# A hybrid attention / DeltaNet layer on 8 cores: four relu buffers and other tiles for the norm's parts in the feed-forward, a transposition one step later, and another order of VectorE's sums in a pair

## The chip, the cores and the metric

One Trainium2 chip, all 8 of its cores, one launch. Each core computes a quarter of the rows of one of the two sequences; no core talks to another. The metric is the time of one execution in device microseconds, taken on the slowest core.

## The reference

One layer over x (2, 8192, 1024) in float32:

```python
u = rms_norm(h, mix_norm_gain)
proj = u @ w_in                    # attention q,k,v | delta q,k,v | gate | decay | beta
A = chunked_rel_attention(...)     # 8 heads of 64, own chunk and 8 chunks before it
B = gated_delta_rule(...)          # conv(4)+SiLU, l2 norms, chunks of 64:
                                   #   T = I + strict(K_beta K^T * decay); value = T^-1 v_beta ...
                                   #   per chunk: v_new = val - kc S; o = qd S + att v_new
                                   #   S = S * cd + kt^T v_new
h = h + concat([rms_norm(A), rms_norm(B) * silu(gate)]) @ w_out
h = h + square(relu(rms_norm(h) @ w_ff1)) @ w_ff2
```

## The kernel before

The program of each core has three stages with a barrier between them: the recurrence (`*_deep`, to about 1060 us), the attention with the output projection (`*_att`, to about 1420 us), and the feed-forward (`*_ffn`, to the end). In each stage one function per engine issues that engine's instructions in a fixed order, and semaphores are the only link between the engines. Nothing reorders an engine's instructions: what stands behind a waiting one waits too.

**Recurrence.** 8192 rows are worked on in 64 tiles of 128 (16 superblocks of 512). The loop over `tau` (slots) has 8 steps `st`; `a = 8 * tau + st` numbers the steps. In a slot TensorE works at once on the pre-work of tile `tau - 5` (`pre`), on the state chain of tile `tau - 9` (`chain`) and on two or more projections with their convolutions. Each function walks over the same steps, so two things at the same step are near each other in time, and within a step the order of the `if` lines is the order on the engine. The first 48 tiles build only the state; the last 16 make outputs too (`own`) and take more work a slot.

The inverse of each tile's triangular matrix is built for two tiles at once (a pair p) in 8 levels, two steps apart: levels 0 to 3 in one slot, 4 to 7 in the next (`PAIR`). TensorE's `product` of level 1 to 5 is added into `XY` by VectorE (`level`, L796); the fifth sum is the last of the pair. At level 6 TensorE multiplies `B0t` by `XY` (L432, waits for the fifth sum) and transposes it, and VectorE copies the product to `Pm` (L799). At level 7 TensorE multiplies `Pm` by `XY` (L435), and VectorE copies it to `Yt` (L803). The next slot's chain starts with `Yt` (L367). In the slots of levels 4 to 7 VectorE's chain has `Vn` (L844) at step 2, the state's sum `Sst` (L850) at step 4, and for own tiles the output sum `Odn` (L855) at step 6. In every fourth slot VectorE also does the decays of a superblock (L906 to L913) at step 3, ahead of level 6.

For each superblock the row scale 1/rms of x is computed: ScalarE squares x (L703), GpSimd scales and takes the power (L1004, L1006, step `X_AT`), TensorE transposes the four columns into a row in PSUM bank 7 (L531, step `RB_AT`), ScalarE copies the row (L709), SyncE stores it to HBM (`RST_AT`, L1243) and loads it back to all partitions as `rbc` (`RLD_AT`, L1249), and VectorE multiplies x by it in eight parts (`U_AT`, L875), which the projections (L594) read. On ScalarE the copy stands ahead of the tanh of the same step (L748).

**Feed-forward.** 8 blocks (`ob`) of 256 rows. `mm1(ob)` makes 32 hidden tiles `ft`, 8 matmuls each (L1768), in four PSUM banks; ScalarE takes each through relu into `rz` (L1817), GpSimd squares it into `aT` (L1878). `mm2(ob)` multiplies `aT` by W2 (L1781), 4 x 32 matmuls; VectorE adds the residual (L1858) and SyncE stores. TensorE's order is mm1(0), mm1(1), mm2(0), mm1(2), mm2(1), and so on. The norm of block ob + 1 is computed during mm1(ob): ScalarE squares `hn` into row sums (`square`, L1799), GpSimd takes scale and power (`row_scale`, L1867, L1869), ScalarE and VectorE scale a half each to `nb_` (L1803, L1831), TensorE transposes (`nT_half`, L1753) and ScalarE and VectorE copy to `nT` (L1809, L1837). At the stage's start VectorE also converts the last 17 tiles of W2 (L1846), each loaded by SyncE (L1905) into one of two buffers; behind them on SyncE's queue stand the residual's loads (L1896) and the loads of `hn` (L1889).

Of the kernel before, what the change touches and what calls it, by code (L numbers as in the profile page):

```python
# [9 lines left out]
AF = mybir.ActivationFunctionType  # L10
ALU = mybir.AluOpType
# [9 lines left out]
def build_program(npre, nown):  # L21
# [22 lines left out]
    with root:  # L44
# [95 lines left out]
        with ExitStack() as s1:  # L140
# [130 lines left out]
            for s_ in range(1, NSB):  # L271
                t_ = 32 * (s_ - 1)
                first = s_ == 1
                X_AT[t_ + (15 if first else 7)] = s_
                RB_AT[t_ + (17 if first else 9)] = s_
                RST_AT[t_ + (18 if first else 10)] = s_
                RLD_AT[t_ + (20 if first else 12)] = s_
                for i_, (j_, st_) in enumerate(((2, 6), (2, 7), (3, 1), (3, 2), (3, 3), (3, 4), (3, 5), (3, 6)) if first else
                                               ((2, 1), (2, 4), (2, 5), (2, 6), (3, 1), (3, 4), (3, 5), (3, 6))):
                    U_AT[t_ + 8 * j_ + st_] = (s_, i_)  # L280
# [510 lines left out]
            def dve_deep(e):  # L791
# [166 lines left out]
                for tau in SLOTS:  # L958
                    if tau == 4:
                        e.wait_ge(s_z, 1)  # L960
                    for st in range(8):
                        a = 8 * tau + st
                        if a in PAIR and PAIR[a][1] == 6:
                            level(*PAIR[a])
                        if 0 <= tau - 5 < T:
                            pre(tau - 5, st)
                        if 0 <= tau - 9 < T:
                            chain(tau - 9, st)
                        if st == 1 and TPRE <= tau - 10 < T:
                            cat_dn(tau - 10 - TPRE)  # L970
                        if st == 3 and tau % 4 == 3 and 0 <= tau // 4 < NSB:
                            columns(tau // 4)
                        if st == 3 and tau % 4 == 0 and 0 <= tau // 4 - 1 < NSB:
                            decays(tau // 4 - 1)
                        if a in PAIR and PAIR[a][1] in (0, 1, 2, 3, 4, 5, 7):
                            level(*PAIR[a])
                        if st == 0 and 0 <= tau - 7 < T:
                            keys_values(tau - 7)
                        if a in SILU:
                            silu(SILU[a])  # L980
                        if a in U_AT:
                            u_part(*U_AT[a])
# [727 lines left out]
        with ExitStack() as s2:  # L1710
# [13 lines left out]

            ORDER = [nown - 2] + [ob for ob in range(nown) if ob != nown - 2]
            aT = [SB(s2, f"aT{i}", [128, 32, SBT], BF16) for i in range(2)]
            rz = [SB(s2, f"rz{i}", [128, SBT]) for i in range(2)]
            fss = [SB(s2, f"fss{i}", [128, 4]) for i in range(TT)]
            mhalf = SB(s2, "mhalfF", [128, 1])
            s_wl, s_wc = pair(s2, "Fwl"), sems(s2, "Fwc")[0]  # L1730
# [10 lines left out]
            def pe_ffn(e):  # L1741
# [15 lines left out]
                def mm1(ob):  # L1757
# [2 lines left out]
                        e.wait_ge(s_nTa, ob)  # L1760
                    for ft in range(32):
                        z = 32 * ob + ft
                        if ob == 0 and nown > 1 and ft in (20, 26):
                            nT_half(1, ft // 26)
                        if z >= 4:
                            e.wait_ge(s_rz, z - 3)
                        for kt in range(8):
# [26 lines left out]
            def act_ffn(e):  # L1794
# [16 lines left out]
                for ob in range(nown):  # L1811
                    for ft in range(32):
                        z = 32 * ob + ft
                        e.wait_ge(s_pz, z + 1)
                        if z >= 2:
                            e.wait_ge(s_aT, z - 1)
                        e.activation(out=rz[z % 2][:], in_=ps[z % 4][:, 0:SBT], func=AF.Relu).then_inc(s_rz, 1)  # L1817
                        if ob + 1 < nown:
                            if ft in (6, 10):
                                square(ob + 1, (ft - 6) // 4)  # L1820
                            if ft == 16:
                                nb_scale(ob + 1)
                            if ob == 0 and ft == 28:
                                nT_hi(1)
                    if 0 < ob < nown - 1:
                        nT_hi(ob + 1)
# [1 line left out]
            def dve_ffn(e):  # L1828
# [8 lines left out]
                    e.tensor_copy(out=flat(nT[ob % 2][:, 0:4, :]), in_=ps[6][:].bitcast(BF16)[:, 0:1024]).then_inc(s_nTd, 1)  # L1837

                for w in range(32 - NPRE2):
                    if w == 7 and nown > 1:  # L1840
                        nb_scale(1)
                    if w == 13 and nown > 1:
                        nT_lo(1)
                    e.wait_ge(s_wl[w % 2], 16 * (w // 2 + 1))
                    for h in range(2):
# [14 lines left out]
                                nT_lo(ob + 2)  # L1860

            def pool_ffn(e):
                def row_scale(ob):
                    for tt in range(TT):
                        n = 2 * (ob - 1) + tt
                        e.wait_ge(s_rs, n + 1)
                        e.tensor_scalar(out=fss[tt][:, 1:2], in0=fss[tt][:, 0:1], scalar1=1.0 / D, scalar2=EPS, op0=ALU.mult, op1=ALU.add).then_inc(s_fm, 1)  # L1867
                        e.wait_ge(s_fm, n + 1)
                        e.tensor_tensor(out=fss[tt][:, 2:3], in0=fss[tt][:, 1:2], in1=mhalf[:], op=ALU.pow).then_inc(s_fr, 1)  # L1869

                e.memset(mhalf[:], -0.5)
                for ob in range(nown):
                    for ft in range(32):
                        z = 32 * ob + ft
                        e.wait_ge(s_rz, z + 1)
                        if ob >= 2 and ft == 0:
                            e.wait_ge(s_po, 4 * (ob - 1))
                        e.tensor_tensor(out=aT[ob % 2][:, ft, :], in0=rz[z % 2][:], in1=rz[z % 2][:], op=ALU.mult).then_inc(s_aT, 1)  # L1878
                        if ft == 12 and ob + 1 < nown:
                            row_scale(ob + 1)  # L1880

            def sp_ffn(e):
                def load_norm(ob):
# [136 lines left out]
```

## Time and profile before

| | us |
|---|---|
| median of 3 runs | 1912.16 (1905.42 to 1919.35) |
| profiled execution | 1915.15 |
| its span (core 0, the slowest) | 1913.6 |
| spans of the 8 cores | 1887.3 to 1913.6 |
| TensorE matmul busy | 1623.5 (85%) |
| VectorE / ScalarE / GpSimd busy | 883.0 / 934.8 / 674.0 |
| mean granted TensorE clock, core 0 | 0.947 of full |

Shares of busy time say little by themselves: in the feed-forward TensorE is busy nearly all the time while VectorE hardly works, in the recurrence all four engines are. What an edit is worth is read from the waits of TensorE in its own stage. The ends of matmuls are modelled, so a stop that the view shows is shorter than the time from the last useful start by up to 0.2 us. A row of busy times gives: stretch, its us, busy us and instructions of PE, PEld, DVE, ACT and POOL, the granted clock, the DMA share and GB/s.

### The profile page before, as it was taken

The numbers are of one execution on the slowest core, as the hardware profiler recorded it, in microseconds if no ns is written. First come the engines' busy times: TensorE is split into PE (matmuls) and PEld (weight loads), VectorE is DVE, ScalarE is ACT, GpSimd is POOL, SyncE is SP. The second block draws the span as 40 slices with busy tenths as digits, with TensorE's granted clock in tenths as the row PEclk, the third lists the DMA queues.
The fourth block names the chain that finished last, engine by engine and source line by source line (L and its number), as shares of the span: only waits on it lengthen the run. The fifth ranks groups of instructions, "written<-read, shape, count | busy, mean of one in ns | idle before, by whom it ended". The sixth has DMA issues, their size and how long they took to land. (4 is left out here: it accounts for less than half of the span.)

```text
span 1913.6 us, 52911 instructions; the slowest of 8 cores (1887.3 to 1913.6 us)
## 1 busy us (share of the span) xinstructions
PE 1623.5 (85%) x19060; PEld 985.5 (52%) x19060; DVE 883.0 (46%) x1687; ACT 934.8 (49%) x2008; POOL 674.0 (35%) x1044
## 2 busy tenths in 40 slices
PE   0699989989998898899965678788776999999998
PEld 0255555555555555555554234334345666666673
DVE  2267877777777765667675223333423000000001
ACT  2466766666666665566664364544333233222220
POOL 7324532232222222233397533321124344323340
PEclk9899999999999999999985789999878999999999
DMA  6533332322233321211043333242635011111101
GB/s 200 176 117 129 129 91 69 95 87 78 90 96 110 109 77 60 89 30 46 20 117 122 111 107 136 89 144 100 222 120 188 12 67 56 66 67 35 45 34 66
DMA packets 63052, 181.78 MB, mean 95 GB/s; under 512 B 6672, under 2 KB 7888, under 8 KB 61648
## 3 DMA queue, kind: packets, MB, share of 16 engines
q1 hardware_dynamic: 62800, 178.40, 28.6%
q8 instruction: 161, 2.64, 0.6%
q14 instruction: 91, 0.75, 0.1%
HBM read 156.32 MB, written 22.05 MB: 93 GB/s over the span
## 5 line engine op out<-in xcount | busy, mean ns | idle before, releaser
L594 PE MATMUL ps<-uT,WinD 128*128 128x512 bf16 x1152 | 323.2, 387 | 42.1 <-DVE uT L875 29.8
L1878 POOL TENSOR_TENSOR aT<-rz 128x256 bf16<-128x256 f32 x256 | 159.0, 630 | 260.4 <-ACT rz L1817 258.2
L1768 PE MATMUL ps<-akT,W1a 128*128 128x256 bf16 x1536 | 179.6, 279 | 26.3 <-ACT rz L1817 17.9
L1817 ACT ACTIVATE rz<-ps 128x256 f32<-128x256 f32 x256 | 95.9, 382 | 196.6 <-PE ps L1768 158.5
L1768 PEld LDWEIGHTS ps<-akT,W1a 128*128 128x128 bf16 x1536 | 152.1, 100 | 54.5 <-issue 32.6
L1059 POOL COPY prw<-prw 128x3 bf16<-128x3 bf16 x144 | 35.5, 246 | 404.0 <-PE ps L606 404.0
L648 ACT ACTIVATE ABt<-ps 128x512 bf16<-128x512 f32 (+1 forms) x320 | 159.5, 553 | 16.6 <-PE ps L402 9.9
L1858 DVE TENSOR_TENSOR xres<-ps,xres 128x512 f32<-128x512 f32 x32 | 22.1, 692 | 307.1 <-PE ps L1781 307.1
L606 PE MATMUL ps<-prw,dgw 128*128 128x512 bf16 x576 | 151.4, 385 | 2.6 <-ACT prw L739 1.8
L594 PEld LDWEIGHTS ps<-uT,WinD 128*128 128x128 bf16 x1152 | 96.2, 99 | 109.6 <-issue 57.6
L739 ACT ACTIVATE prw<-ps 128x512 bf16<-128x512 f32 x144 | 86.2, 599 | 123.7 <-PE ps L594 123.5
L1509 ACT ACTIVATE PT<-ps 128x512 bf16<-128x512 f32 x140 | 75.8, 594 | 95.8 <-PE ps L1418 95.8
L796 DVE TENSOR_TENSOR XY<-ps,XY 128x512 bf16<-128x512 f32 x160 | 109.2, 683 | 19.9 <-PE ps L429 19.3
L748 ACT ACTIVATE thb<-ps 128x512 f32<-128x512 f32 x160 | 94.4, 590 | 46.6 <-PE ps L606 45.6
L1054 POOL TENSOR_TENSOR sqk<-ckT 128x512 bf16<-128x512 bf16 x64 | 69.3, 1082 | 114.0 <-DVE ckT L934 113.7
L606 PEld LDWEIGHTS ps<-prw,dgw 128*128 128x128 bf16 x576 | 55.9, 99 | 76.9 <-issue 13.7
L875 DVE TENSOR_TENSOR uT<-xTq,rbc 128x512 bf16<-128x512 f32 x128 | 89.3, 705 | 6.9 <-DMA rbc<-r_row 4.0
L1393 PE MATMUL ps<-prw,WinD 128*128 128x512 bf16 x224 | 61.7, 426 | 30.1 <-PEq L140 13.1
L934 DVE SCALAR_TENSOR_TENSOR ckT<-thb,ps 128x512 bf16<-128x512 f32 x64 | 43.9, 686 | 78.9 <-ACT thb L748 78.7
L428 PE MATMUL ps<-XY,ABt 64*64 64x64 bf16 x1280 | 68.6, 195 | 8.2 <-DVE XY L796 8.2
L990 POOL TENSOR_TENSOR Scl<-Sst,sc 128x512 f32<-128x512 f32 x64 | 71.0, 1110 | 7.4 <-DVE Sst L850 7.3
L1454 PE MATMUL ps<-uT,catT 128*128 128x512 bf16 x256 | 69.4, 420 | 4.4 <-DVE xres L1592 3.0
(275 smaller groups left out, 3892.4 us busy)
## 6 DMA issues: line engine op xcount, KB each, us to landing
xTq<-xsT SPq DMA_DIRECT2D x64, 512.0 KB, 4.3
xtok<-xs SPq DMA_DIRECT2D x56, 512.0 KB, 4.1
stgA<-w_ff SPq DMA_DIRECT2D x47, 512.0 KB, 4.4
out<-xres SPq DMA_DIRECT2D x32, 512.0 KB, 2.7
xres<-w_ff SPq DMA_DIRECT2D x17, 512.0 KB, 4.3
catdn<-w_in SPq DMA_DIRECT2D x16, 512.0 KB, 5.9
xres<-xs SPq DMA_DIRECT2D x16, 512.0 KB, 5.8
xres<-out SPq DMA_DIRECT2D x16, 512.0 KB, 3.8
```

The lines of the kernel that those rows point to most:

```text
L594: m = e.matmul(bank[:, 0:512], lhsT=Wc(kt, c0, c0 + 128), rhs=U[:, kt, :], start=(kt == 0), stop=(kt == 7))
L606: m = e.matmul(ps[q % 2][:, 0:512], lhsT=dgw[:, p, j, :], rhs=prw[:, p, j:j + 512], start=(j == 0), stop=(j == 3))
L648: e.activation(out=ABt[i][l % 2][:].rearrange("p a h c -> p (a h c)")[:, 0:w], in_=pab[i][:, 0:w], func=AF.Copy).then_inc(s_AB, 1)
L739: e.activation(out=prw[:, p, 3:515], in_=ps[q % 2][:, 0:512], func=AF.Copy).then_inc(s_prw, 1)
L748: e.activation(out=thb[NSI[q] % 2][:], in_=ps[q % 2][:, 0:512], func=AF.Tanh, scale=0.5).then_inc(s_th, 1)
L796: e.tensor_tensor(out=X, in0=ps[4][:, 0:512], in1=X, op=ALU.add).then_inc(s_XY, 1)
L875: e.tensor_tensor(out=uT[s % 2][:, i, :], in0=xTq[v % 2][:, i % 2, :], in1=rbc[:], op=ALU.mult).then_inc(s_u, 1)
L990: e.tensor_tensor(out=Scl[:], in0=Sst[:], in1=col4(sc[s % 2][:, 3, 4 * t:4 * t + 4]), op=ALU.mult).then_inc(s_Sc, 1)
L1509: e.activation(out=flat(PT[par][n % 2][:]), in_=ps[par][:, 0:512], func=AF.Exp, bias=(hmask if kb < 4 else 0.0)).then_inc(s_xp[par], 1)
L1768: m = e.matmul(ps[z % 4][:, 0:SBT], lhsT=W1c(kt, ft), rhs=nT[ob % 2][:, kt, :], start=(kt == 0), stop=(kt == 7))
L1817: e.activation(out=rz[z % 2][:], in_=ps[z % 4][:, 0:SBT], func=AF.Relu).then_inc(s_rz, 1)
L1878: e.tensor_tensor(out=aT[ob % 2][:, ft, :], in0=rz[z % 2][:], in1=rz[z % 2][:], op=ALU.mult).then_inc(s_aT, 1)
```

## The change

It has four parts. In the recurrence the row scale's transposition, its copy, store and load each move one step later (the power that feeds them does not). VectorE does the fifth and the last level of a pair ahead of the other work of their steps, and level 6 (`Pm`) behind it. In the feed-forward `rz` has four buffers instead of two. And the norm's parts move to other tiles: ScalarE's squares from 6 and 10 to 6 and 12, GpSimd's row scale from both at 12 to one at 9 and one at 15, ScalarE's scaling from 16 to 19; for block 1 TensorE's transpositions from 20 and 26 to 24 and 28, the copies from 28 to 30, and VectorE's scaling and copy from ahead of conversions 7 and 13 to 6 and 11.

```diff
@@ recurrence
-                RB_AT[t_ + (17 if first else 9)] = s_
-                RST_AT[t_ + (18 if first else 10)] = s_
-                RLD_AT[t_ + (20 if first else 12)] = s_
+                RB_AT[t_ + (18 if first else 10)] = s_
+                RST_AT[t_ + (19 if first else 11)] = s_
+                RLD_AT[t_ + (21 if first else 13)] = s_
...
-                        if a in PAIR and PAIR[a][1] == 6:
+                        if a in PAIR and PAIR[a][1] in (5, 7):
                             level(*PAIR[a])
                         if 0 <= tau - 5 < T:
                             pre(tau - 5, st)
...
-                        if a in PAIR and PAIR[a][1] in (0, 1, 2, 3, 4, 5, 7):
+                        if a in PAIR and PAIR[a][1] in (0, 1, 2, 3, 4, 6):
                             level(*PAIR[a])
@@ feed-forward
-            rz = [SB(s2, f"rz{i}", [128, SBT]) for i in range(2)]
+            rz = [SB(s2, f"rz{i}", [128, SBT]) for i in range(4)]
...
-                        if ob == 0 and nown > 1 and ft in (20, 26):
-                            nT_half(1, ft // 26)
+                        if ob == 0 and nown > 1 and ft in (24, 28):
+                            nT_half(1, ft // 28)
...
-                        if z >= 2:
-                            e.wait_ge(s_aT, z - 1)
-                        e.activation(out=rz[z % 2][:], in_=ps[z % 4][:, 0:SBT], func=AF.Relu).then_inc(s_rz, 1)
+                        if z >= 4:
+                            e.wait_ge(s_aT, z - 3)
+                        e.activation(out=rz[z % 4][:], in_=ps[z % 4][:, 0:SBT], func=AF.Relu).then_inc(s_rz, 1)
                         if ob + 1 < nown:
-                            if ft in (6, 10):
-                                square(ob + 1, (ft - 6) // 4)
-                            if ft == 16:
+                            if ft in (6, 12):
+                                square(ob + 1, ft // 12)
+                            if ft == 19:
                                 nb_scale(ob + 1)
-                            if ob == 0 and ft == 28:
+                            if ob == 0 and ft == 30:
                                 nT_hi(1)
...
-                    if w == 7 and nown > 1:
+                    if w == 6 and nown > 1:
                         nb_scale(1)
-                    if w == 13 and nown > 1:
+                    if w == 11 and nown > 1:
                         nT_lo(1)
...
-                def row_scale(ob):
-                    for tt in range(TT):
-                        n = 2 * (ob - 1) + tt
...
+                def row_scale(ob, tt):
+                    n = 2 * (ob - 1) + tt
...
-                        e.tensor_tensor(out=aT[ob % 2][:, ft, :], in0=rz[z % 2][:], in1=rz[z % 2][:], op=ALU.mult).then_inc(s_aT, 1)
-                        if ft == 12 and ob + 1 < nown:
-                            row_scale(ob + 1)
+                        e.tensor_tensor(out=aT[ob % 2][:, ft, :], in0=rz[z % 4][:], in1=rz[z % 4][:], op=ALU.mult).then_inc(s_aT, 1)
+                        if ft in (9, 15) and ob + 1 < nown:
+                            row_scale(ob + 1, ft // 15)
```

## Rows read from the trace of the kernel before

**Rows 1.** The page's first line.
```profile
span 1913.6 us, 52911 instructions; the slowest of 8 cores (1887.3 to 1913.6 us)
```

**Rows 2.** Waits, 100 to 1060 us, TensorE: us in total, times, longest.
```profile
PE ps L432 <- DVE XY L796: 17.7, 22, 2.1
PE ps L435 <- DVE Pm L799: 9.3, 10, 1.0
PE ps L531 <- POOL xrs L1006: 9.0, 10, 0.9
...
PE ps L531 <- DVE Kd L817: 3.8, 4, 1.1
```

**Rows 3.** Timeline (start, us, instruction, idle before) of two transpositions; last row: DMA issues.
```profile
405.43 0.38 PE L531 MATMUL ps<-ident_f,xrs 128*4 128x128 f32 x2 [0.94 <-POOL xrs L1006]
...
455.45 1.04 POOL L1006 TENSOR_TENSOR xrs<-xms,mhalf 128x4 f32<-128x4 f32 x1
...
456.63 0.38 PE L531 MATMUL ps<-ident_f,xrs 128*4 128x128 f32 x2 [0.94 <-POOL xrs L1006]
...
rbc<-r_row SPq DMA_DIRECT2D x16, 256.0 KB, 3.3
```

**Rows 4.** Timeline of TensorE, ScalarE and SyncE, 69 to 90 us.
```profile
69.72 0.58 PE L531 MATMUL ps<-ident_f,xrs 128*4 128x128 f32 x2 [8.03 <-POOL xrs L1006]
...
70.45 0.27 ACT L709 ACTIVATE xrow<-ps 4x128 f32<-4x128 f32 x1 [9.01 <-PE ps L531]
...
72.81 0.27 SPq L1243 DMA_DIRECT2D r_row<-xrow  x1
...
89.77 1.01 PE L594 MATMUL ps<-uT,WinD 128*128 128x512 bf16 x2 [4.76 <-DVE uT L875]
```

**Rows 5.** Timeline of VectorE and TensorE, 420 to 451 us, two pairs.
```profile
420.05 0.69 DVE L844 CAST Vn<-ps 128x512 bf16<-128x512 f32 x1
420.65 0.68 DVE L796 TENSOR_TENSOR XY<-ps,XY 128x512 bf16<-128x512 f32 x1
...
421.48 0.28 PE L432 MATMUL ps<-XY,B0t 64*64 64x64 bf16 x4 [1.09 <-DVE XY L796]
...
449.37 0.69 DVE L799 CAST Pm<-ps 64x512 bf16<-64x512 f32 x1
...
450.20 0.41 PE L435 MATMUL ps<-XY,Pm 64*64 64x64 bf16 x8 [0.97 <-DVE Pm L799]
```

**Rows 6.** Timeline, 1443 to 1480 us; the chain's load; busy times, 1480 to 1490 us.
```profile
1443.79 0.76 DVE L1846 CAST catdn<-xres 128x512 bf16<-128x512 f32 x2 [1.82 <-DMA xres<-w_ff]
1444.47 0.75 DVE L1831 TENSOR_SCALAR nb<-hn,fss 128x1024 bf16<-128x1024 f32 x1
...
1445.36 0.90 PE L1753 MATMUL ps<-ident_bf,nb 128*128 128x128 bf16 x7 [4.02 <-DVE nb L1831]
...
1472.33 5.92 DMA hn<-out
...
1479.95 2.29 PE L1768 MATMUL ps<-akT,W1a 128*128 128x256 bf16 x10 [8.02 <-ACT rz L1817]
...
1480.00:1490.00 10.00, 10.00 (x72) 8.00 (x73) 1.02 (x1) 5.24 (x13) 7.80 (x14) 0.77 0.01 2
```

**Rows 7.** Timeline of TensorE in blocks 3 and 7; the chain's load of hn.
```profile
1588.84 9.77 PE L1768 MATMUL ps<-akT,W1a 128*128 128x256 bf16 x88
1599.42 7.15 PE L1768 MATMUL ps<-akT,W1a 128*128 128x256 bf16 x64 [0.81 <-ACT rz L1817]
1606.86 2.05 PE L1768 MATMUL ps<-akT,W1a 128*128 128x256 bf16 x16 [0.29 <-ACT rz L1817]
1609.19 1.03 PE L1768 MATMUL ps<-akT,W1a 128*128 128x256 bf16 x8 [0.28 <-ACT rz L1817]
...
1824.43 21.12 PE L1768 MATMUL ps<-akT,W1a 128*128 128x256 bf16 x192
...
1593.28 4.45 DMA hn<-out
```

More of the change, by code:

```diff
@@ L1862, in pool_ffn @@
             def pool_ffn(e):
-                def row_scale(ob):
-                    for tt in range(TT):
-                        n = 2 * (ob - 1) + tt
[L1866 to L1869, printed above, removed]
+                def row_scale(ob, tt):
+                    n = 2 * (ob - 1) + tt
+                    e.wait_ge(s_rs, n + 1)
+                    e.tensor_scalar(out=fss[tt][:, 1:2], in0=fss[tt][:, 0:1], scalar1=1.0 / D, scalar2=EPS, op0=ALU.mult, op1=ALU.add).then_inc(s_fm, 1)
+                    e.wait_ge(s_fm, n + 1)
+                    e.tensor_tensor(out=fss[tt][:, 2:3], in0=fss[tt][:, 1:2], in1=mhalf[:], op=ALU.pow).then_inc(s_fr, 1)
                 e.memset(mhalf[:], -0.5)
```

## The prediction

> **What bounds the kernel now.** The profiled execution took 1915.15 us around a span of 1913.6 us [rows 1]; the median of the runs shown is 1912.16 us, 3.0 us less. I make the sum against 1915.15 us and take those 3.0 us off at the end. TensorE is the engine to watch, so I read its waits first. In the recurrence stage (100 to 1060 us) it waits for VectorE's last sum of a tile pair (L432, 17.7 us in 22 waits), for VectorE's copy of the product behind it (L435, 9.3 us in 10), and at the row scale's transposition L531 for GpSimd (9.0 us in 10) and for VectorE (3.8 us in 4) [rows 2]. These are the places that the first two parts of the diff touch. In the feed-forward stage the timeline shows TensorE continuous but for three short stops in each block [rows 7], and one of 8.02 us at 1480 us [rows 6]. Whatever shortens TensorE's chain in these places shortens the span, unless the time comes back at its next wait, so each edit is asked for that.
>
> **Row scale one step later.** The transposition needs GpSimd's power, which ends at 455.45 + 1.04 = 456.49 us; TensorE has stood 0.94 us when it starts L531 at 456.63 [rows 3]. 32 steps lie between L531 at 405.43 and at 456.63 us, so a step is 1.60 us. One step later TensorE first does that step's projections, then a level and a product of the pair; these do not need the scale, and the wait is covered. ScalarE's copy of the result moves too, so the tanh behind it is no longer held. The scale's path is two DMAs on SyncE's queue (both moved a step, nothing is put ahead of them but their neighbours of that step) and the load lands in 3.3 us [rows 3]. It was issued 5 steps before VectorE's first use, 8.0 us of program, and is now issued 4 before, 6.4 us; hidden, and if the cover were gone the piece missing would be stalled on by the projections. The gain is all of L531's waits behind 100 us, 9.0 + 3.8 = 12.8 us [rows 2]; bounds 0 (the next wait takes it) and 12.8. I take 12.0, near the upper one, as the work that follows (level, values, projection) hangs on TensorE's own pace and no other wait of rows 2 stands in that step.
>
> The first scale is a case of its own. TensorE stands 8.03 us before L531 at 69.72, and GpSimd's late power stays where it is. But ScalarE stands too (9.01 us before its copy at 70.45), with a tanh and the square of the next rows of x queued behind. SyncE waits for that square before it loads the next rows, and only then stores the scale, at 72.81, though the copy ended at 70.72 [rows 4]. Moved, the tanh and the square run inside the stop, and the store goes at about 70.8: 2.0 us earlier. That chain (store, load, u parts) ends the wait of 4.76 us before 89.77 [rows 4]. Gain 2.0 us; bounds 0 and 2.1.
>
> **VectorE's order in a pair.** Two cases alternate in the 20 pairs of the dense part. (a) Without decays: VectorE does Vn (420.05), then the sum (420.65), and TensorE has stood 1.09 us when L432 starts at 421.48 [rows 5]. The sum first starts it 0.60 us sooner. But the copy Pm now stands behind the state's sum (0.60 us more), so TensorE, which did not wait there, comes 0.5 early and waits some 0.2. I take 0.35 gained a pair. (b) With decays, Pm starts at 449.37 behind them and TensorE has stood 0.97 us at L435 [rows 5]. Now the state's sum is in between, so this wait grows by 0.60; ScalarE's state copy and tanh, and so the last copies Yt, come 0.6 sooner, which ends a later wait. I take 0.15 lost a pair. Ten of each: 3.5 - 1.5 = 2.0 us gained. Bounds: 10 x 0.60 lost with nothing gained in (a), -6, and 20 x 0.60, +12; near zero because each saved turn of VectorE is paid by another. In the tail, where projections have ended (last three pairs), the waits at L432 are up to 2.1 us [rows 2], and the final copies no longer queue behind the output sum, which waits for TensorE. I take 0.6, 0.6 and 0.9, together 2.0 us; bounds 0 and 4.
>
> **Feed-forward, start.** TensorE waits 4.02 us at 1445.36 for the normalised tiles. With the parts at other tiles and VectorE's scaling a load earlier that wait goes. VectorE's scaling takes 0.75 us and now falls ahead of the conversion at 1443.79, before which VectorE stood 1.82 us for a load, so the stream of W2 is not delayed; the low half's copy (of that size) lies in such a gap too [rows 6]. GpSimd's power of the second half now follows tile 15 rather than 12. TensorE stood before tile 20 from 1445.36 - 4.02 = 1441.34, so tile 15 had ended by 1441.34 - 4 x 0.873 = 1437.8 and its square and the power, some 2 us, by about 1440, before VectorE asks at 1443.79 - 1.82 = 1441.97 [rows 6, 7]. But none of this is gained: the next block's first square needs a load that lands at 1472.33 + 5.92 = 1478.25, behind the W2 stream, and TensorE starts again at 1479.95 [rows 6]. The wait of 8.02 us becomes about 13. Gain 0, bounds -1.5 (conversions slower beside a now busier GpSimd, each some 0.4 us) and +0.5.
>
> The clock: in the 10 us from 1480 the granted clock was 0.77, so part of that stretch ran at 1.2 GHz, after 8 us of standing still [rows 6]. "TensorE: Matmul & The Clock Gate" of the Trainium skill (Why this matters for your kernels) says that idle gaps between bursts drop the clock to half; by it the longer stop would give one more slow start, which the trace shows already, and no gain that I count. By that rule an estimate stays at 0, and the trace agrees that the drop follows the stop.
>
> **Feed-forward, steady.** A tile of 8 matmuls without a stop takes 0.873 us (24 tiles in 21.12 us less a 0.16 us tail) [rows 7]. From 1588.84 to 1599.42 are 11 tiles: 10.58 - 9.60 = 0.98 lost. To 1606.86 are 8: 7.44 - 6.98 = 0.46 lost. To 1609.19 are 2: 2.33 - 1.75 = 0.58 lost. The first is the relu behind the square that waits for hn, landed at 1593.28 + 4.45 = 1597.73; neither the square's tile (6) nor the load moves, so it stays. The other two come of ScalarE's turns behind GpSimd: with two buffers relu z waits for square z - 2, and the four small row-scale instructions, all after tile 12, hold that square. With four buffers and the scale split over tiles 9 and 15, ScalarE may run four ahead and GpSimd's delay of about 2 us is inside 4 x 0.873. So 0.46 + 0.58 = 1.04 us a block, in the five blocks 2 to 6 (block 1 starts at half clock, block 7 has no norm parts): 5.2 us. Bounds 0 and 5 x 2.02 = 10.1.
>
> **Sum.** 12.0 + 2.0 + 2.0 + 2.0 + 0 + 5.2 = 23.2 us. 1915.15 - 23.2 = 1892, less 3.0: 1889 us.
>
> **Rivals.**
> (1) *The row scale's stop is handed on.* ScalarE's tanh and VectorE's product release the next projection; were they on their own schedule TensorE would wait there. Against it: the tanh is itself freed by the move. It gives back 12.0: 1901 us. 0.17.
> (2) *The two buffers were not what held ScalarE in the steady blocks*; the change does not do there what it says, and the late load holds all three stops: 5.2 back, 1894 us. Against it: the last two stops lie 9 and 11 us after that load has landed [rows 7]. 0.08.
> (3) *The pair order loses.* All dense pairs pay 0.60 at L435 and (a) gains nothing: 20 x 0.6 = 12, and the 2.0 goes: 1903 us. 0.07.
> (4) *Slower.* Pm behind the state's sum closes a ring: VectorE stands for TensorE's state product, TensorE for Pm, in all 32 pairs. From 23.2/32 = 0.73 us a pair the whole gain is gone; with the sum's 0.69 and as much again in waiting, 1.4 x 32 = 45 us, it would be 1936 us. For it is that the wait at L435 exists already (0.97); against it that it exists in 10 pairs only. 0.03.
> (5) *More.* All of the steady blocks' 2.02 us and the pairs' upper bounds for half of them: 4.9 + 5 more, 1879 us. 0.07.
>
> **How the numbers follow.** The forecast has 0.58, with an own range of 1883 to 1896 us from the bounds of its smaller terms. 1 per cent, 19.1 us, is about what a measurement of this kernel can tell from no change; it lies at 1893 us. Under it are nine tenths of the forecast, all of (5) and a third of (2): 0.61 faster. Over 1931 is (4): 0.03 slower. The rest, 0.36, is the same. The range that leaves out less than 2 in 10 reaches from (5) to (3): 1878 to 1904 us.
>
> **What would show it.** L531 with no stop before it in the dense part, and the first one's store about 2 us sooner; L432's stop at about 0.5 us in the pairs without decays, L435's at about 1.6 in those with; the stop at about 1445 us gone and the one before the first square of the second block grown to 13 us; in the steady blocks one stop only, the eight and the two tiles behind it in 6.98 and 1.75 us instead of 7.44 and 2.33. Wrong would be: new waits of TensorE on L594 or L398 right behind L531, waits on L435 in most pairs, or the three stops of a block unchanged.

## The result and the profile after

| | before | after |
|---|---|---|
| median of 20 runs each, taken in turn (us) | 1908.62 | 1900.15 |
| range (us) | 1904.07 to 2002.35 | 1892.7 to 2007.18 |
| ratio | | 0.995, 95% interval 0.9936 to 0.9964 |
| profiled execution, span (us) | 1913.6 | 1912.1 |

The change makes the kernel 0.5% faster, some 9.5 us (0.005 x 1908.62). Forecast were 1889 us and a gain of 23.2. Less than half of it came. (The forecast was made against a median of 1912.16 us; against 1908.62 the same gain would be 1885.4.)

```profile
core 0: 1879.6 us, clock 0.954
core 1: 1887.4 us, clock 0.946
...
core 4: 1912.1 us, clock 0.932
core 5: 1901.6 us, clock 0.935
...
die 0 (median of its cores): 1887.7 us, clock 0.952
die 1 (median of its cores): 1904.8 us, clock 0.938
```

These are spans and mean granted clocks of the kernel after. Three of its 20 runs (1994 to 2007 us) had the cores of one die at a lower granted clock and are left out of the ratio, and in this profiled run the same came in part: cores 4 and 5 took 369 and 366 us from pair 19 to pair 29, where the other six took some 348, and cores 6 and 7 took 14 and 16 us more than the others at the end. So the longest span, 1912.1 us beside 1913.6, says nothing of the change; die 0's median is 1887.7 us, where it was 1894.5. Every row of after below is from core 0, and stage times are medians over the eight cores.

**Where the time went, by stage.** Each stage begins at the same instruction of TensorE in every kernel: L432 of pairs 2, 19 and 29, the first matmul of the attention, of the feed-forward's blocks. The first column of numbers is the program's start to L432 of pair 2. The cores of one kernel lie up to 5 us from such a median in the start, and mostly within 2 us in the others (in a few cases up to 7). The attention (344.6 and 342.6 us) and the end (83.4 and 83.4) are left out: no edit touches them.

| us, median of 8 cores | start | pairs 2 to 19 | 19 to 29 | 29 to attention | mm1(0) to mm1(2) | mm1(2) to mm1(7) |
|---|---|---|---|---|---|---|
| before | 182.3 | 438.5 | 351.5 | 88.9 | 108.1 | 294.1 |
| after | 184.8 | 434.7 | 348.7 | 88.5 | 107.8 | 289.2 |
| forecast for after | 179.2 | 428.7 | 348.5 | 86.9 | 108.1 | 288.9 |

(The forecast's 12.0 for the row scale is split by where L531's waits stood before in core 0: 1.2 of the 12.8 us ahead of pair 2, so 1.1; 8.3 between pairs 2 and 19, so 7.8; 3.2 between 19 and 29, so 3.0.) The feed-forward came out as forecast, and so did the pairs 19 to 29. The largest difference is in the dense pairs, 6.0 us, the next in the start, 5.6.

**Waits.** TensorE's waits, 100 to 1060 us, core 0 after, answering to [rows 2] (us in total, times, longest):

```profile
PE ps L435 <- DVE Pm L799: 25.4, 24, 2.0
...
PE ps L432 <- DVE XY L796: 10.2, 13, 2.8
...
PE ps L367 <- DVE Yt L803: 3.3, 10, 0.5
```

Of L531's 12.8 us of waits one of 0.2 us is left. L432 fell from 17.7 to 10.2 us. But L435, VectorE's copy `Pm`, rose from 9.3 us in 10 waits to 25.4 in 24, and the longest doubled. More came there than L432 gave up.

**A pair with decays.** Timeline of VectorE and TensorE after (start, us, instruction, idle before), which answers to the last two rows of [rows 5], and the row of busy times for the 2 us behind it:

```profile
388.19 0.42 DVE L906 CAST Pr<-ps 128x256 bf16<-128x256 f32 x1
...
389.65 0.49 DVE L913 TENSOR_TENSOR Pr<-r,Pr 32x256 bf16<-32x256 f32 x1
390.17 0.69 DVE L850 TENSOR_TENSOR Sst<-ps,Scl 128x512 f32<-128x512 f32 x1
390.89 0.69 DVE L799 CAST Pm<-ps 64x512 bf16<-64x512 f32 x1
...
391.74 0.44 PE L435 MATMUL ps<-XY,Pm 64*64 64x64 bf16 x8 [1.97 <-DVE Pm L799]
392.11 1.89 PE L594 MATMUL ps<-uT,WinD 128*128 128x512 bf16 x4
...
392.00:394.00 2.00, 2.00 (x11) 0.55 (x10) 1.35 (x3) 1.11 (x3) 0.93 (x1) 0.50 0.00 0
```

The decays (L906 to L913) and the state's sum (L850) now both stand ahead of `Pm`, and TensorE stands 1.97 us where it stood 0.97. What the prediction had not looked for is in the next two lines: the granted clock of 392 to 394 us is 0.50, which is 1.2 GHz, and the four matmuls of L594 take 1.89 us. One decays pair later, behind a stop as long, they run at full clock:

```profile
443.51 0.41 PE L435 MATMUL ps<-XY,Pm 64*64 64x64 bf16 x8 [1.98 <-DVE Pm L799]
443.85 1.04 PE L594 MATMUL ps<-uT,WinD 128*128 128x512 bf16 x4
```

**The first row scale.** SyncE's queue, the load before and then three rows after, which answer to the third row of [rows 4]:

```profile
75.65 0.33 SPq L1249 DMA_DIRECT2D rbc<-r_row  x1
```

```profile
67.39 0.27 SPq L1243 DMA_DIRECT2D r_row<-xrow  x1
73.23 0.33 SPq L1146 DMA_DIRECT2D xtok<-xs  x1
73.74 0.33 SPq L1249 DMA_DIRECT2D rbc<-r_row  x1
```

The store left as forecast, right behind the copy. But the load left 6.35 us behind the store, where it had been 2.84 (72.81 to 75.65). It now stands behind a load of x (L1146) that waits for a square of ScalarE.

**Feed-forward.** Timeline of TensorE, one row of before, then core 0 after, the start of the stage and block 3, answering to [rows 6, 7]; the last row is from the chain of after:

```profile
1462.16 9.77 PE L1768 MATMUL ps<-akT,W1a 128*128 128x256 bf16 x88 [2.77 <-DVE akT L1837]
```

```profile
1417.29 0.61 PE L1753 MATMUL ps<-ident_bf,nb 128*128 128x128 bf16 x8
...
1429.73 11.37 PE L1768 MATMUL ps<-akT,W1a 128*128 128x256 bf16 x88 [4.40 <-DVE akT L1837]
1453.12 13.36 PE L1768 MATMUL ps<-akT,W1a 128*128 128x256 bf16 x104 [12.02 <-ACT rz L1817]
...
1560.03 9.77 PE L1768 MATMUL ps<-akT,W1a 128*128 128x256 bf16 x88
...
1570.50 11.51 PE L1768 MATMUL ps<-akT,W1a 128*128 128x256 bf16 x104 [0.71 <-ACT rz L1817]
1581.85 7.15 PE L1768 MATMUL ps<-akT,WinD 128*128 128x256 bf16 x64
...
1445.40 6.02 DMA hn<-out
```

The stop of 4.02 us ahead of the first transpositions is gone. The one ahead of the next block's first tile grew from 2.77 to 4.40 us and the one ahead of the first square's tile from 8.02 to 12.02; TensorE's restart at 1453.12 is still set by the load of `hn`, which lands at 1451.42. In block 3 one stop is left of three.

### The profile page after: what moved, and what is told of

It reads as the page before. It is cut to its first block and busy times, and to the rows that moved or that the text cites. A ratio compares the mean times of both kernels' runs of the same rounds, so it can differ in the third digit from the quotient of the medians.

```text
span 1912.1 us, 52909 instructions; the slowest of 8 cores (1879.6 to 1912.1 us)
## 1 busy us (share of the span) xinstructions
PE 1637.2 (86%) x19060; PEld 995.2 (52%) x19060; DVE 890.4 (47%) x1687; ACT 938.0 (49%) x2008; POOL 671.2 (35%) x1044
## 5 line engine op out<-in xcount | busy, mean ns | idle before, releaser
L594 PE MATMUL ps<-uT,WinD 128*128 128x512 bf16 x1152 | 333.4, 397 | 41.5 <-DVE uT L875 30.0
L1768 PE MATMUL ps<-akT,W1a 128*128 128x256 bf16 x1536 | 175.5, 278 | 27.1 <-ACT rz L1817 18.5
L1059 POOL COPY prw<-prw 128x3 bf16<-128x3 bf16 x144 | 29.1, 202 | 421.5 <-PE ps L606 421.3
L648 ACT ACTIVATE ABt<-ps 128x512 bf16<-128x512 f32 (+1 forms) x320 | 159.4, 552 | 19.3 <-PE ps L402 13.5
L594 PEld LDWEIGHTS ps<-uT,WinD 128*128 128x128 bf16 x1152 | 98.9, 101 | 110.9 <-issue 70.9
L1509 ACT ACTIVATE PT<-ps 128x512 bf16<-128x512 f32 x140 | 75.8, 594 | 89.8 <-PE ps L1418 89.7
L875 DVE TENSOR_TENSOR uT<-xTq,rbc 128x512 bf16<-128x512 f32 x128 | 94.8, 748 | 12.7 <-DMA rbc<-r_row 7.7
L815 DVE TENSOR_TENSOR Ks<-ps,sc 128x512 bf16<-128x512 bf16 x64 | 44.1, 689 | 62.1 <-PE ps L483 61.9
```

The source lines that it names most:

```text
L594: m = e.matmul(bank[:, 0:512], lhsT=Wc(kt, c0, c0 + 128), rhs=U[:, kt, :], start=(kt == 0), stop=(kt == 7))
L648: e.activation(out=ABt[i][l % 2][:].rearrange("p a h c -> p (a h c)")[:, 0:w], in_=pab[i][:, 0:w], func=AF.Copy).then_inc(s_AB, 1)
L875: e.tensor_tensor(out=uT[s % 2][:, i, :], in0=xTq[v % 2][:, i % 2, :], in1=rbc[:], op=ALU.mult).then_inc(s_u, 1)
L1509: e.activation(out=flat(PT[par][n % 2][:]), in_=ps[par][:, 0:512], func=AF.Exp, bias=(hmask if kb < 4 else 0.0)).then_inc(s_xp[par], 1)
L1768: m = e.matmul(ps[z % 4][:, 0:SBT], lhsT=W1c(kt, ft), rhs=nT[ob % 2][:, kt, :], start=(kt == 0), stop=(kt == 7))
```

## The experiments

Theory A: the row scale's gain is real, and VectorE's new order of the pair eats a part of it, by `Pm` standing behind the decays and the state's sum. Rival B: the pair order is neutral and the scale's stop is handed on, that is, TensorE stands as long at its next wait. Ratios are to the kernel before, run on the same chip in the same session. A table of the pairs stands behind the runs.

**One part at a time, and `Pm` first.** The scale's step alone (before, with these lines):

```diff
-                RB_AT[t_ + (17 if first else 9)] = s_
-                RST_AT[t_ + (18 if first else 10)] = s_
-                RLD_AT[t_ + (20 if first else 12)] = s_
+                RB_AT[t_ + (18 if first else 10)] = s_
+                RST_AT[t_ + (19 if first else 11)] = s_
+                RLD_AT[t_ + (21 if first else 13)] = s_
```

> Only the row scale's transposition, copy, store and load one step later; all else as before. Theory A (the stop at the transposition is truly gained, and what ate it in the changed kernel is the other order on VectorE): about 11 us faster than before, ratio 0.994, TensorE's waits on L435 still near 9 us in 10. Rival B (the stop is handed on to the next wait of TensorE): within 3 us of before, with as many us of new waits on L594, L398 or L460. In both, the load of the scale behind SyncE's load of x comes about 6 us after the store instead of 1.3, and at the first scale the projections' wait for u is not shorter than before.

Measured 0.9942 (0.9915 to 0.997). Pairs 2 to 19 take 429.0 us, 9.5 less than before, and 19 to 29 take 348.3, 3.2 less. So the stop is not handed on: this half of rival B falls.

The pair order alone:

```diff
-                        if a in PAIR and PAIR[a][1] == 6:
+                        if a in PAIR and PAIR[a][1] in (5, 7):
                             level(*PAIR[a])
...
-                        if a in PAIR and PAIR[a][1] in (0, 1, 2, 3, 4, 5, 7):
+                        if a in PAIR and PAIR[a][1] in (0, 1, 2, 3, 4, 6):
                             level(*PAIR[a])
```

> Only VectorE's order in a pair (last sum and last copies first, the copy Pm behind the state's sum). Theory A: slower than before by 4 to 8 us (ratio 1.002 to 1.004): the wait at L435 grows to about 2.0 us in pairs with decays, and in about four of ten of these half clock is granted right behind it, about 1.5 us each. Rival B (neutral or a small gain, as the prediction had it): 2 to 4 us faster, L435's waits together below 18 us.

Measured 1.0021 (0.9999 to 1.0042). Pairs 2 to 19 take 441.9 us, 3.5 more than before. Its waits have the same sign as those of after:

```profile
PE ps L435 <- DVE Pm L799: 23.0, 24, 2.0
PE ps L531 <- DVE Kd L817: 9.6, 13, 1.1
PE ps L432 <- DVE XY L796: 8.8, 13, 1.5
```

The stage and the waits are as theory A had them, and the other half of rival B, a neutral or useful order, falls by the stage; the ratio's interval reaches down to no change. L531 keeps its waits here, as the scale's step is that of before.

The feed-forward parts alone, that is everything of the diff from `rz` down:

```diff
-            rz = [SB(s2, f"rz{i}", [128, SBT]) for i in range(2)]
+            rz = [SB(s2, f"rz{i}", [128, SBT]) for i in range(4)]
...
-                            if ft in (6, 10):
-                                square(ob + 1, (ft - 6) // 4)
+                            if ft in (6, 12):
+                                square(ob + 1, ft // 12)
```

> Only the feed-forward's part of the change (four relu buffers, the norm's parts at other tiles). Theory A and the prediction: 5 us faster (ratio 0.9974); the stop before the first square of the second block grows from 8 to 13 us, the later blocks lose two of three stops. Rival: the gain needs the first block's too and then is 10 us.

Measured 0.9942 (0.9915 to 0.9968). The five blocks take 289.3 us against 294.1, and mm1(0) to mm1(2) 108.0 against 108.1. 4.8 us are 0.25%, a little less than the near end of the ratio's interval; the other stages show nothing that would explain more. The rival's 10 us would fit the ratio, but the stages do not show them, and the two halves of this edit, below, measure 0.9976 and 0.998.

The changed kernel with levels 5, 6 and 7 all first on VectorE:

```diff
-                        if a in PAIR and PAIR[a][1] in (5, 7):
+                        if a in PAIR and PAIR[a][1] in (5, 6, 7):
...
-                        if a in PAIR and PAIR[a][1] in (0, 1, 2, 3, 4, 6):
+                        if a in PAIR and PAIR[a][1] in (0, 1, 2, 3, 4):
```

> The changed kernel, with the copy Pm back ahead of the state's sum (levels 5, 6 and 7 all first on VectorE). Theory A: 8 to 12 us faster than the changed kernel (ratio to before about 0.990): L435's wait in pairs with decays near 1.2 us instead of 2.0, none in the others, and no half clock in the dense part. Rival B: Pm's place does not matter, ratio 0.995 as the changed kernel.

Measured 0.9905 (0.9876 to 0.9935), and 429.3 us for pairs 2 to 19 against 434.7 after. Moving one instruction a pair back gives 5.4 us, and L435's wait in the pairs with decays is 1.25 us, with no half clock behind it. Rival B falls.

**The changed kernel with the pair order of before:**

```diff
-                        if a in PAIR and PAIR[a][1] in (5, 7):
+                        if a in PAIR and PAIR[a][1] == 6:
...
-                        if a in PAIR and PAIR[a][1] in (0, 1, 2, 3, 4, 6):
+                        if a in PAIR and PAIR[a][1] in (0, 1, 2, 3, 4, 5, 7):
```

> The changed kernel with the order of VectorE's levels as before: only the scale's step and the feed-forward parts remain. Theory A (Pm behind the state's sum ate the gain): ratio to before about 0.990, pairs 2 to 19 in about 429 us against 438.5 before and 434.7 in the changed kernel, half clock between 120 and 600 us at most 3.4 us a core. Rival B (the scale's gain is handed on and the order is neutral): 0.995 as the changed kernel, 434 us.

Measured 0.9928 (0.9908 to 0.9949), pairs 2 to 19 in 431.0 us. The stage time is nearer to theory A's 429 than to rival B's 434; the interval of the ratio overlaps that of the changed kernel, so the stage decides and not the total. With the pair order this stage takes 434.7 us, without it 431.0: it costs 3.7 us, and each of the eight cores with it (434.0 to 438.3) lies above each without it (428.5 to 433.5).

**The load of the scale at its old step.** The previous kernel, with

```diff
-                RLD_AT[t_ + (21 if first else 13)] = s_
+                RLD_AT[t_ + (20 if first else 12)] = s_
```

> As the run before it (scale's step, feed-forward parts), but the load of the scale stays at the step of before (20 and 12), so it stands on SyncE's queue ahead of the load of x that waits for ScalarE's square. Theory A (that queue ate the 2.0 us of the first scale): first store 72.8 to about 67.5 us, load about 3 us behind it instead of 6, the first part of u 2 to 3 us earlier, 2 us less in total (ratio 0.989). Rival (the first scale's path is bound by something else, GpSimd's power or VectorE): the first part of u at the same time, no change. In the dense part nothing changes under either, since the load lands before its use anyway.

Measured 0.9911 (0.9892 to 0.9929). SyncE's queue:

```profile
72.25 0.27 SPq L1243 DMA_DIRECT2D r_row<-xrow  x1
74.34 0.33 SPq L1249 DMA_DIRECT2D rbc<-r_row  x1
77.77 0.33 SPq L1146 DMA_DIRECT2D xtok<-xs  x1
```

The load is ahead of the load of x again. The store is no earlier than in the kernel before, as GpSimd's power itself came later in this execution; the path is read from the power's end to VectorE's first part of u (L875), median of 8 cores: 9.52 us before, 11.54 after, 11.25 in the run with the load late, 7.34 here. So the move of the transposition and the store gives 2.2 us, which is the 2.0 that the prediction had counted, and the move of the load takes 3.9 us away. The ratio alone can't tell this kernel from the previous one.

**Decays behind `Pm`.** The previous kernel (scale's step with the load at its old one, feed-forward parts, pair order of before), and in the dense part:

```diff
-                        if st == 3 and tau % 4 == 0 and 0 <= tau // 4 - 1 < NSB:
+                        if st == (4 if tau - 9 < TPRE else 3) and tau % 4 == 0 and 0 <= tau // 4 - 1 < NSB:
                             decays(tau // 4 - 1)
```

> As the run before it, and in the 48 dense tiles VectorE's decays of a superblock stand one step later, behind Pm and the state's sum of the pair instead of ahead of them. Theory A (what VectorE does ahead of Pm is what TensorE stands for at L435, and each such stop costs its length): the stop of 0.97 us in some nine pairs goes, 8 to 9 us less, ratio 0.985, pairs 2 to 19 in about 420 us. Rival C (the stop is handed on, to the part of the chain that reads the decays or to L367): 0.989, 429 us.

Measured 0.9798 (0.9778 to 0.9818), median 1874.59 us: more than forecast. Pairs 2 to 19 take 416.2 us, 13.5 less than without this edit. Timeline of VectorE and TensorE:

```profile
380.11 0.69 DVE L799 CAST Pm<-ps 64x512 bf16<-64x512 f32 x1
380.84 0.69 DVE L850 TENSOR_TENSOR Sst<-ps,Scl 128x512 f32<-128x512 f32 x1
...
381.45 0.41 DVE L906 CAST Pr<-ps 128x256 bf16<-128x256 f32 x1
...
381.83 0.43 PE L435 MATMUL ps<-XY,Pm 64*64 64x64 bf16 x8
```

`Pm` starts with no decays ahead of it and L435 has no stop. The stop before `Yt`'s use (0.38 us) goes too, so 0.98 + 0.38 = 1.36 us a pair, nine pairs: 12.2 of the 13.5. Rival C falls: nothing is handed on. From pair 19 to pair 29, where some slots are still dense, 3.6 us more go (348.3 to 344.7).

**`Pm` late only without decays.** The changed kernel with

```diff
-                        if a in PAIR and PAIR[a][1] in (5, 7):
+                        if a in PAIR and PAIR[a][1] in ((5, 7) if PAIR[a][0] % 2 else (5, 6, 7)):
...
-                        if a in PAIR and PAIR[a][1] in (0, 1, 2, 3, 4, 6):
+                        if a in PAIR and PAIR[a][1] in ((0, 1, 2, 3, 4, 6) if PAIR[a][0] % 2 else (0, 1, 2, 3, 4)):
```

> The changed kernel, but Pm stands behind the state's sum only in pairs without decays; in the pairs with decays levels 5, 6 and 7 are all first, so that what stands ahead of Pm is as before. Theory A (the loss sits in the decays pairs, where a stop of 2 us is followed by half clock): close to the run with Pm first in all pairs, ratio 0.991, pairs 2 to 19 in 429 to 431 us, half clock between 120 and 600 us at most 3.4 us a core. Rival D (the loss is in the waits of the other pairs too): 0.994 to 0.995, 433 us or more.

Measured 0.9928 (0.9905 to 0.9951), pairs 2 to 19 in 430.3 us. Inside theory A's range by the stage; the ratio says neither. Rival D falls: the loss is in the decays pairs.

**The two halves of the feed-forward's edit.** Four buffers with the parts at their old tiles:

```diff
-            rz = [SB(s2, f"rz{i}", [128, SBT]) for i in range(2)]
+            rz = [SB(s2, f"rz{i}", [128, SBT]) for i in range(4)]
...
-                        if z >= 2:
-                            e.wait_ge(s_aT, z - 1)
+                        if z >= 4:
+                            e.wait_ge(s_aT, z - 3)
...
```

> The kernel before with four relu buffers, all the norm's parts at their old tiles. Theory E (the prediction's: with two buffers relu z waits for square z - 2, and GpSimd's small instructions hold that square): the five blocks from mm1(2) to mm1(7) take about 289.5 us instead of 294.1, the block's second and third stops are gone, ratio 0.9975. Rival F (the tiles are what counts): 294 us, ratio 1.000.

And the new tiles with two buffers (with them the other lines of the change's feed-forward part that move block 1's pieces):

```diff
-                            if ft in (6, 10):
-                                square(ob + 1, (ft - 6) // 4)
-                            if ft == 16:
+                            if ft in (6, 12):
+                                square(ob + 1, ft // 12)
+                            if ft == 19:
...
-                        if ft == 12 and ob + 1 < nown:
-                            row_scale(ob + 1)
+                        if ft in (9, 15) and ob + 1 < nown:
+                            row_scale(ob + 1, ft // 15)
...
```

> The kernel before with the norm's parts at the new tiles and two relu buffers. Theory E: GpSimd's four small instructions are split in two pairs, each of which still holds one square, so 292 to 294 us from mm1(2) to mm1(7) and ratio 0.999 to 1.000. Rival F: 289.5 us and 0.9975. At the stage's start the stop before the normalised tiles goes and the next one grows by the same, under either.

Measured 0.998 (0.9965 to 0.9995) and 288.8 us with the buffers alone, 0.9976 (0.9963 to 0.9988) and 290.2 us with the tiles alone, 289.2 with both. Block 3, TensorE's timeline, the buffers alone and then the tiles alone:

```profile
1573.79 9.77 PE L1768 MATMUL ps<-akT,W1a 128*128 128x256 bf16 x88
1583.93 11.51 PE L1768 MATMUL ps<-akT,W1a 128*128 128x256 bf16 x104 [0.37 <-ACT rz L1817]
```

```profile
1566.11 9.77 PE L1768 MATMUL ps<-akT,W1a 128*128 128x256 bf16 x88
1576.73 11.60 PE L1768 MATMUL ps<-akT,W1a 128*128 128x256 bf16 x104 [0.85 <-ACT rz L1817]
```

The second and third stops are gone in both. Each edit is nearly enough by itself, and both theories had expected that one of them would give little or nothing. From the start of the 104 matmuls to the next row, 1595.29 us with the buffers alone and 1588.41 with the tiles alone, are 11.36 us and 11.68: two buffers still cost 0.3 us a block there, in five blocks the 1.4 us between 288.8 and 290.2.

**Decays late and all three levels first,** and **the changed kernel with the decays at step 5.** Both diffs are against the changed kernel; the first kernel is that of "Decays behind `Pm`" but for the levels:

```diff
-                RLD_AT[t_ + (21 if first else 13)] = s_
+                RLD_AT[t_ + (20 if first else 12)] = s_
...
-                        if a in PAIR and PAIR[a][1] in (5, 7):
+                        if a in PAIR and PAIR[a][1] in (5, 6, 7):
...
-                        if st == 3 and tau % 4 == 0 and 0 <= tau // 4 - 1 < NSB:
+                        if st == (4 if tau - 9 < TPRE else 3) and tau % 4 == 0 and 0 <= tau // 4 - 1 < NSB:
...
-                        if a in PAIR and PAIR[a][1] in (0, 1, 2, 3, 4, 6):
+                        if a in PAIR and PAIR[a][1] in (0, 1, 2, 3, 4):
```

> The run with the decays behind Pm, and all three last levels of a pair first on VectorE. If the waits at L432 for the fifth sum (19.8 us in 21 in that run) are on the path, they halve as they did where Pm was first in all pairs, and 3 to 10 us more are gained: ratio 0.975 to 0.978, pairs 2 to 19 in 406 to 413 us. If what is saved at L432 is waited for at L435, as the runs without a change of the decays suggest: 0.980, 415 to 417 us.

```diff
-                        if st == 3 and tau % 4 == 0 and 0 <= tau // 4 - 1 < NSB:
+                        if st == (5 if tau - 9 < TPRE else 3) and tau % 4 == 0 and 0 <= tau // 4 - 1 < NSB:
```

> The changed kernel, Pm behind the state's sum in all pairs, but in the 48 dense tiles the decays stand at step 5, behind Pm. Theory A (VectorE's decays and the state's sum add up ahead of Pm, and the stop of 2 us with its half clock is their sum): the long stop shrinks to that of the pairs without decays, some 0.3 us, half clock between 120 and 600 us at most 3.4 us a core, pairs 2 to 19 in 416 to 419 us, ratio 0.981 to 0.983. Rival G (Pm behind the state's sum is enough by itself for a long stop and half clock): 425 us or more, 0.987.

The first: 0.9808 (0.9788 to 0.9829), 415.7 us for pairs 2 to 19. L432's waits halved, but next to nothing came off (416.2 to 415.7). Its waits:

```profile
PE ps L432 <- DVE XY L796: 10.2, 13, 2.4
PE ps L428 <- DVE XY L796: 6.8, 7, 2.5
PE ps L367 <- DVE Yt L803: 6.7, 11, 0.7
PE ps L460 <- ACT nWT L660: 6.2, 5, 2.6
```

With the decays late and the old order the same rows read:

```profile
PE ps L432 <- DVE XY L796: 19.8, 21, 3.1
...
PE ps L428 <- DVE XY L796: 8.3, 8, 3.1
...
PE ps L460 <- ACT nWT L660: 4.0, 3, 2.5
```

and `Yt` has 2.6 us in 3 waits. Of the 9.6 us that L432 gives up, 4.1 come back at `Yt` and 2.2 at L460; the rest is spread over smaller rows. The second forecast had the time right and the place wrong: L435 has no such waits.

The second: 0.9856 (0.9836 to 0.9876), median 1882.64, pairs 2 to 19 in 417.4 us, 17.3 less than the changed kernel, with `Pm` still behind the state's sum. Rival G falls. Theory A has the stage time right and no half clock behind any of the 72 stops, but L435's stop is 0.08 us where it had 0.3, and the ratio is a little above its range.

**The pairs, kernel by kernel.** Stops of TensorE (from the trace's starts and modelled ends) and the period from one pair's L432 to the next, us, medians over pairs 2 to 18 of eight cores. "Half" counts, of 72 decays pairs, those in which L435 to `Yt`'s first use took over 4.0 us (3.0 to 3.6 otherwise), as in the rows of 391.74 us above. The granted clock between these two starts was 0.5 in just these pairs, the 32 and the 22, and in none of the rest.

| kernel | decays pair: stop L432 | L435 | Yt | period | other pair: L432 | L435 | Yt | period | half |
|---|---|---|---|---|---|---|---|---|---|
| before | 0.17 | 0.97 | 0.39 | 26.04 | 1.09 | 0 | 0.13 | 25.36 | 0 |
| scale + feed-forward | 0.17 | 0.98 | 0.38 | 24.93 | 1.09 | 0 | 0.13 | 25.36 | 0 |
| after | 0 | 1.98 | 0 | 24.81, half: 26.29 | 0.49 | 0.29 | 0.31 | 25.54 | 32 |
| pair order alone | 0 | 1.98 | 0 | 25.63, half: 27.08 | 0.49 | 0.29 | 0.31 | 25.95 | 22 |
| after, all levels first | 0 | 1.25 | 0.38 | 24.64 | 0.49 | 0 | 0.60 | 25.71 | 0 |
| after, `Pm` late without decays | 0 | 1.25 | 0.38 | 24.64 | 0.49 | 0.29 | 0.31 | 25.71 | 0 |
| load at old step, decays late | 0.17 | 0 | 0 | 23.58 | 1.09 | 0 | 0.13 | 25.26 | 0 |
| the same, all levels first | 0 | 0 | 0.21 | 23.16 | 0.49 | 0 | 0.60 | 25.56 | 0 |
| after, decays at step 5 | 0 | 0.08 | 0.21 | 23.37 | 0.49 | 0.29 | 0.30 | 25.50 | 0 |

The line of after against the one above it carries the case. At full clock a decays pair gains 0.12 us and another loses 0.18: the order is neutral. At half clock a decays pair takes 26.29 - 24.81 = 1.48 us more. 32 in 72 is four a core: 4 x 1.48 = 5.9 us. By the means, with all nine decays periods and eight others, after loses 9 x 0.38 + 8 x 0.14 = 4.5 us to the line above, against 3.7 by the stage times. The means also say what is left without the half clock: a decays pair at full clock has 24.83 against 25.11 us, the others 25.73 against 25.59, so the order would gain 9 x 0.28 - 8 x 0.14 = 1.4 us, and the 5.9 make that a loss of 4.5. The line "after, all levels first" agrees: beside after at full clock it gains 0.17 in a decays pair and loses 0.17 in another, so what moving `Pm` back gave is the half clock.

## Why the prediction was wrong, step by step

| term | forecast | measured | from |
|---|---|---|---|
| scale a step later | 12.0 | 10.0 to 12.7 | dense 7.5 (beside the feed-forward parts) to 9.5 (alone), pairs 19 to 29 2.5 to 3.2 |
| first scale | 2.0 | -2.0 | power to first u part, 9.52 to 11.54; the start itself took 2.5 us more, with cores up to 5 us apart |
| pair order, dense | 2.0 | -3.7 | 431.0 to 434.7 |
| tail | 2.0 | 0.4 | 88.9 to 88.5, inside the spread of 88.2 to 89.8 |
| feed-forward, start | 0 | 0.3 | 108.1 to 107.8, inside the spread of the cores (106 to 110) |
| feed-forward, steady | 5.2 | 5.0 | 294.1 to 289.2 |

The measured terms make 10.0 to 12.7 us, beside 9.5 by the ratio, which is that of the slowest cores.

**The pair order is the step that failed**, "(a) ... 0.35 gained a pair" and "(b) ... 0.15 lost a pair". The stops themselves were forecast in the right places: L432's at 0.5 (0.49), L435's at 1.6 (1.98, so 1.0 more than before where 0.60 was counted), L435 to wait "some 0.2" in the others (0.29). Two things were not forecast. In (a) the sum over the stops is 1.09 + 0.13 before and 0.49 + 0.29 + 0.31 after: a saving of 0.60 is paid back at two places, where the prediction paid back one. And (b) was costed at full clock. Behind the stop of 1.98 us TensorE ran at 1.2 GHz in 32 of 72 pairs, and those 5.9 us a core are as much as the term's whole miss, 2.0 + 3.7 = 5.7. Without them the order would have gained some 1.4 us by the means, near the 2.0, but not as forecast: the pairs with decays gained and those without lost, where the prediction had it the other way round. The prediction had the row in hand that warned of it: it quoted the drop behind the stop of 8 us in the feed-forward and did not ask what a stop that it was itself doubling would do.

**The first scale failed on a sentence about a queue**: "nothing is put ahead of them but their neighbours of that step". The neighbour of the load's new step is a load of x that waits for ScalarE's square. The store did leave 2 us earlier against the power, and the load lost 4: this term's miss. In the dense part the same step costs nothing: in after the load still leaves 5.6 us before its first use, against 10.3 with only the load at its old step, and no new wait for it shows.

**The tail** was taken at 2.0 us from L432's stops alone. In core 0 after, L432's stops in the last three pairs make 5.4 us where they made 5.2, and L435 has new ones of 0.7 to 1.4 us, as `Pm` is late there too; only the wait for the last `Yt` fell, from 1.9 to 0.5 us.

**What held.** The row scale's stops were gained and not handed on: the period of a decays pair fell by 1.11 us, from 26.04 to 24.93, where a stop of 0.94 went. Rival (1) had 0.17 and did not happen. The feed-forward's start gave nothing clear although the stop of 4 us went, as the load of `hn` behind the W2 stream sets the restart. The steady blocks gave 5.0 for 5.2, for a reason that was only half right: beside the new tiles the buffers give some 1 us, and beside the buffers the tiles give nothing that can be told, so the size was right in part by luck. Rival (2) fell. Rival (3) named the right place and the right sign at L435 in the pairs, but its price, 0.60 in every pair, is not what the runs show: without half clock the order costs nothing. Rival (4) didn't happen: nothing closed a ring (by its own terms, 1889 + 45, its time is 1934 us and not 1936). Nor did (5).

**The missed opportunity** lay in [rows 5], last row: L435 stood 0.97 us behind VectorE's decays, which nothing needs at that step. Put behind `Pm`, they take the ratio from 0.9911 to 0.9798, 13.5 + 3.6 us by the stages from pair 2 to pair 29, which is more than the whole diff gave. At 1874.59 us this version beats both kernels. It was made with the old pair order; with the levels first it is the same (0.9808). The decays' move was not run by itself on the kernel before.

## What to carry to other kernels

When an edit lengthens a stop of TensorE, cost the matmuls behind it at both clocks, not only the stop. When several engines hand work round in a loop, a turn moved ahead on one engine is gained only if what it displaces is not waited for next; here the winner was to move what nobody in the loop waits for (the decays), not to permute what somebody does. And a moved DMA issue must be read against every issue between the old place and the new on its queue, with what each of them waits for.

## What the runs showed of the hardware that was not expected

TensorE's granted clock fell to half behind stops of 1.98 us in a part of the kernel where it is otherwise some 90% busy, in 32 of 72 such stops in one kernel and 22 of 72 in another, and in none of 72 in each of the kernels where the same stop is 1.25 us or less. Why one stop is followed by it and the next, in the medians as long (1.98 and 1.98 us), is not, remains open. That the stop is the cause rests on this alone, that the drop came and went with it from kernel to kernel. A kernel with the same delay filled by other matmuls wasn't tried.

"TensorE: Matmul & The Clock Gate" of the Trainium skill (Why this matters for your kernels) says that idle gaps between bursts of matmuls bring the clock down to half; the gaps that it warns of are longer than these. The trace agrees that half clock comes behind a stop (0.50 from 392 to 394 us), and where the two differ, in how long the stop has to be, the measurement decides: here 1.97 us were followed by it.
